# The second input projection reads x times both norm weights; one factor by token on its output tiles in place of two norm passes

### Which function is being tuned?

```python
    x = x + g2 * sqrelu_mlp(hl2, w_mlp1[i], w_mlp2[i])
    return rmsnorm(x, final_norm_w)
...
        hn = rms_norm(h, norm_mix_g[i])     # h is the result of the line above
        proj = hn @ w_in[i]                 # 2048 -> 3072 columns
        conv_a = proj[..., :D_CONV]
        conv_gate = proj[..., D_CONV:2 * D_CONV]
        ssm_u = proj[..., 2 * D_CONV:]
...
    h = h + y @ w_out[i]                    # h itself, with the first norm only, goes on
```

### What does the change do?

The weights of both norms are multiplied once into `core.gain`. During the last layer of the MLP, one tile behind it, ScalarE rounds x times that product, VectorE takes the rest, ScalarE squares x (plain, and times the first norm's weight) and GpSimd adds the squares. The stage `norm_first` is gone. In `in2`, TensorE makes the token sums with three products by ones or by EPS; ScalarE and VectorE make from them one factor by token, 1 / sqrt(mean of gained squares + EPS * (mean of plain squares + EPS)), by which VectorE multiplies each of the 24 output tiles. VectorE also puts the first norm on x, one tile behind each of output tiles 4 to 19.

```diff
+class SplitBeside(Beside):
+    def issue(self, pool):
+        for n in range(1, KD):
+            self.done["squared"].wait(pool, n + 1)
+            if n > 1:
+                self.done["summed"].wait(pool, n - 1)
+            for j, total in enumerate(self.sums):
+                so_far = self.squares[:, 0, j] if n == 1 else total
+                ins = pool.tensor_tensor(total, so_far, self.squares[:, n % 2, j], ALU.add)
+            ins.then_inc(self.done["summed"].sem, 1)
+
+    def round(self, act, n):
+        core, x, zero = self.core, self.core.x[:, n, :], self.core.small[:, ZERO_COL:ZERO_COL + 1]
+        self.done["grown"].wait(act, n + 1)
+        act.activation(self.parts[:, n, 0, :], x, ACT.Identity, bias=zero,
+                       scale=self.gains[0][:, n:n + 1]).then_inc(self.done["rounded"].sem, 1)
+        if n == 0:
+            self.room(act)
+        if n >= 2:
+            self.done["summed"].wait(act, max(n - 2, 1))
+        ins = act.activation(self.squares[:, n % 2, 0, :], x, ACT.Square)
+        if len(self.gains) > 1:
+            ins = act.activation(self.squares[:, n % 2, 1, :], x, ACT.Square, bias=zero, scale=self.gains[1][:, n:n + 1])
+        ins.then_inc(self.done["squared"].sem, 1)
+
+    def split(self, dve, n):
+        self.done["rounded"].wait(dve, n + 1)
+        dve.scalar_tensor_tensor(self.parts[:, n, 1, :], self.core.x[:, n, :], self.gains[0][:, n:n + 1],
+                                 self.parts[:, n, 0, :].bitcast(F32), ALU.mult, ALU.subtract)
+
+    def scalar(self, act, turns):       # at output tile n: tile n - 1 of x
+        if turns[0]:
+            self.round(act, turns[0] - 1)
+    def after_tile(self, dve, n):
+        if n:
+            self.split(dve, n - 1)
+    def last_scalar(self, act):
+        self.round(act, KD - 1)
+    def last_vector(self, dve):
+        self.split(dve, KD - 1)
+
+class LateNorms:
+    def ready(self, dve):
+        dve.memset(self.weight, EPS).then_inc(self.scaled.sem, 1)
+
+    def tensor(self, pe):
+        plain, gained = self.sums
+        both, first = self.total
+        pe.wait_ge(self.scaled.sem, self.scaled.base + 1)
+        pe.matmul(both, self.core.ones[:], gained, start=True, stop=False)
+        pe.matmul(both, self.weight, plain, start=False, stop=True).then_inc(self.summed.sem, 1)
+        pe.matmul(first, self.core.ones[:], plain, start=True, stop=True).then_inc(self.summed.sem, 1)
+
+    def scalar(self, act):
+        for n, (std, bias) in enumerate(((self.both, EPS_SQUARED_COL), (self.first, EPS_COL))):
+            act.wait_ge(self.summed.sem, self.summed.base + n + 1)
+            act.activation(std, self.total[n], ACT.Sqrt, bias=self.core.small[:, bias:bias + 1],
+                           scale=1.0 / D).then_inc(self.rooted.sem, 1)
+
+    def inverse(self, dve, n):
+        dve.wait_ge(self.rooted.sem, self.rooted.base + n + 1)
+        std = (self.both, self.first)[n]
+        if n == 0:
+            self.core.dve.step(dve, dve.reciprocal(std, std))
+        else:
+            dve.reciprocal(std, std).then_inc(self.scaled.sem, 1)
+            dve.wait_ge(self.scaled.sem, self.scaled.base + 2)
...
 def split_stage(core, src, dst, tiles):
...
+            dve.tensor_tensor(core.gain[:, 0:KD], core.prm["final1"], core.prm["norm_mix"], ALU.mult)
...
 def linear_stage(core, name, layers, next_w, loads=(), begin_next=True, squares_of=None, beside=None, late=None):
...
                         ins = dve.tensor_tensor(slot, slot, ps[:, s % 2 + 2 * j, 0:T], ALU.add)
+                        if layer.scale is not None:
+                            core.dve.step(dve, ins)
+                            if n == 0 and layer is layers[0]:
+                                late.inverse(dve, 0)
+                            ins = dve.tensor_tensor(slot, slot, layer.scale, ALU.mult)
                     ins.then_inc(core.summed, 1)
...
+            if late is not None:
+                late.tensor(pe)
...
-            down = [Layer("w_mlp2", KD, [hidden[:, c * KD:(c + 1) * KD]], finish=gated(core, 5, c == chunks - 1),
-                          first=c * 2 * KD, squares=c == chunks - 1, steps=3 if c == chunks - 1 else 0)
-                    for c in range(chunks)]
...
-    rms_stage(core, "norm_first", core.x, core.x, KD, core.prm["final1"], squares=core.squares,
-              sum_result=True)
+            split = SplitBeside(core, (core.gain[:, 0:KD], core.prm["final1"]), parts, turns.trig, sums, turns.all_saved)
+            down = [Layer("w_mlp2", KD, [hidden[:, c * KD:(c + 1) * KD]], first=c * 2 * KD,
+                          finish=gated(core, 5, grown=split.done["grown"].sem if c == chunks - 1 else None),
+                          own=split if c == chunks - 1 else None) for c in range(chunks)]
...
+class MixerInput(MixerSetup):
+    def after_tile(self, dve, n):
+        if n == 2:
+            self.late.inverse(dve, 1)
+        if 4 <= n < 4 + KD:
+            k = n - 4
+            x = self.core.x[:, k, :]
+            dve.scalar_tensor_tensor(x, x, self.core.prm["final1"][:, k:k + 1], self.first_rstd, ALU.mult, ALU.mult)
...
             linear_stage(core, "in2", [
-                Layer("w_in_2", HT, [parts], into=rows(0), source=h, norm=Norm(core.x, core.prm["norm_mix"])),
-                Layer("w_in_2", HT, [parts], first=2 * HT,
+                Layer("w_in_2", HT, [parts], into=rows(0), scale=scale),
+                Layer("w_in_2", HT, [parts], first=2 * HT, scale=scale,
                       shape=lambda act, n, slots: act.activation(slots[0], slots[0], ACT.Sigmoid),
                       finish=lambda dve, n, slots: dve.tensor_copy(proj[:, n + HT, :], slots[0])),
-                Layer("w_in_2", HT, [parts], first=4 * HT, into=rows(2)),
-            ], ("w_glu", 0), beside=MixerSetup(core, s5, sb3))
+                Layer("w_in_2", HT, [parts], first=4 * HT, into=rows(2), scale=scale),
+            ], ("w_glu", 0), beside=MixerInput(core, s5, sb3, late), late=late)
```

More of the change, by code:

```diff
@@ L53 @@
 MLP_TILES = 64
-EPS_COL, ZERO_COL, QUARTER_COL = 0, 1, 2
+EPS_COL, ZERO_COL, QUARTER_COL, EPS_SQUARED_COL = 0, 1, 2, 3
 CONV31 = 31
@@ L96, with __init__, wait @@
 class Signal:
-    def __init__(self, sem):
-        self.sem, self.base = sem, 0
+    def __init__(self, sem, base=0):
+        self.sem, self.base = sem, base
+    def wait(self, eng, n):
+        eng.wait_ge(self.sem, self.base + n)
 class Chain:
@@ L158, in __init__ @@
         self.hyena_signals = {n: self.sem(f"hyena_{n}") for n in ("turned", "token", "spectrum", "product", "result")}
+        self.spare = []
         self.dve = Chain(self.sem("vector_step"))
@@ L500, in after_tile, with __init__ @@
                               ALU.subtract)
+class SplitBeside(Beside):
+    def __init__(self, core, gains, parts, squares, sums, room=lambda act: None):
+        self.room = room
+        self.core, self.gains, self.parts, self.squares, self.sums = core, gains, parts, squares, sums
+        self.done = {n: core.spare.pop() for n in ("grown", "rounded", "squared", "summed")}
+    def issue(self, pool):
[34 more added lines that the diff above has]
+        self.split(dve, KD - 1)
@@ new lines, with __init__, over @@
+class LateNorms:
+    def __init__(self, core, sums, weight, first, both):
+        self.core, self.sums, self.weight, self.first, self.both = core, sums, weight, first, both
+        self.total = core.ps[:, NORM_BANK, 0:T], core.ps[:, NORM_BANK - 1, 0:T]
+        _, self.summed, self.rooted, self.scaled = core.norm_signals
+    def ready(self, dve):
[20 more added lines that the diff above has]
+            dve.wait_ge(self.scaled.sem, self.scaled.base + 2)
+    def over(self):
+        self.summed.base += 2
+        self.rooted.base += 2
+        self.scaled.base += 2
@@ L682, in _ @@
             dve.memset(core.ones[:], 1.0)
-            for col, value in ((EPS_COL, EPS), (ZERO_COL, 0.0), (QUARTER_COL, 0.25)):
+            for col, value in ((EPS_COL, EPS), (ZERO_COL, 0.0), (QUARTER_COL, 0.25), (EPS_SQUARED_COL, EPS * EPS)):
                 dve.memset(core.small[:, col:col + 1], value)
@@ L771, in __init__ @@
     def __init__(self, w, tiles, rhs, into=None, shape=None, finish=None, first=0, quarters=4, source=None, steps=0,
-                 squares=False, norm=None, ready=0):
+                 squares=False, norm=None, ready=0, own=None, scale=None):
         self.squares, self.norm, self.ready = squares, norm, ready
+        self.own, self.scale = own, scale
         self.w, self.tiles, self.rhs, self.into, self.shape, self.finish = w, tiles, rhs, into, shape, finish
@@ L788, in sum_tiles, with linear_stage @@
         half //= 2
-def linear_stage(core, name, layers, next_w, loads=(), begin_next=True, squares_of=None, beside=None):
+def linear_stage(core, name, layers, next_w, loads=(), begin_next=True, squares_of=None, beside=None, late=None):
     nc, ps = core.nc, core.ps
@@ L804, in linear_stage @@
```

(100 more changed lines are left out.)

### What did one profiled run look like?

One profiled execution on the slowest core, in us unless ns is written; L12 is line 12 of the kernel. 1 busy time (PEld: TensorE's weight loads), 2 busy tenths in 40 slices (PEclk: granted clock), 3 DMA queues, 4 the chain that ended last, 5 costly groups with the idle time before them and its releaser, 6 DMA issues. The chain is left out here.

```text
span 4078.7 us, 66391 instructions
## 1 busy us (share of the span) xinstructions
PE 3812.4 (93%) x22156; PEld 3152.5 (77%) x22156; DVE 2762.0 (68%) x5258; ACT 2093.3 (51%) x3913; POOL 248.2 (6%) x287
## 2 busy tenths in 40 slices
PE   7899997879999998996899998999879999999998
PEld 2567765768888887865788787888768888888887
DVE  3564346778886667786865575788786676666667
ACT  1443333456665554575454444555685555555554
POOL 4011100000000000041100000000000000000000
PEclk9999999989999999998999998999999999999999
DMA  9887660346776664531555454666417766666665
GB/s 349 291 306 252 248 226 1 114 152 212 213 216 192 187 188 148 174 115 49 177 173 184 145 162 142 212 215 207 150 49 221 224 206 188 190 188 188 190 185 160
DMA packets 204817, 753.75 MB, mean 185 GB/s; under 512 B 23859, under 2 KB 23892, under 8 KB 202708
## 3 DMA queue, kind: packets, MB, share of 16 engines
q1 hardware_dynamic: 176020, 647.07, 50.9%
q0 software_dynamic: 27168, 98.93, 6.8%
q10 hardware_dynamic: 1440, 5.24, 0.3%
HBM read 725.99 MB, written 25.17 MB: 184 GB/s over the span
## 5 line engine op out<-in xcount | busy, mean ns | idle before, releaser
L207 DVE TENSOR_TENSOR weights_lo<-ring,weights_hi 128x512 fp32r<-128x512 f32 x2240 | 1520.6, 693 | 969.1 <-ACT weights_hi L200 958.5
L200 ACT ACTIVATE weights_hi<-ring 128x512 fp32r<-128x512 f32 x2240 | 1399.0, 631 | 1397.7 <-PE ps L988 1335.6
L988 PE MATMUL ps<-expert_parts,weights_hi 128*128 128x512 f32 x4224 | 1459.9, 394 | 12.7 <-DVE expert_parts L946 7.5
L988 PE MATMUL ps<-expert_parts,weights_lo 128*128 128x256 f32 x4224 | 1141.5, 280 | 0.0
L988 PEld LDWEIGHTS ps<-expert_parts,weights_hi 128*128 128x128 f32 x4224 | 779.2, 189 | 174.7 <-issue 14.9
L988 PEld LDWEIGHTS ps<-expert_parts,weights_lo 128*128 128x128 f32 x4224 | 797.1, 189 | 21.5
L988 PE MATMUL ps<-mlp_parts,weights_hi 128*128 128x512 f32 x1024 | 354.2, 394 | 16.7 <-PEq L740 15.8
L988 PE MATMUL ps<-hidden,weights_hi 128*128 128x512 f32 x1024 | 351.5, 392 | 0.6 <-DVE weights_lo L207 0.6
L988 PE MATMUL ps<-mlp_parts,weights_lo 128*128 128x256 f32 x1024 | 277.1, 281 | 0.0
L988 PE MATMUL ps<-hidden,weights_lo 128*128 128x256 f32 x1024 | 275.9, 280 | 0.0
L988 PE MATMUL ps<-h_parts,weights_hi 128*128 128x512 f32 x704 | 266.1, 406 | 8.0 <-PEq L607 8.0
(11 more groups left out here) (499 smaller groups left out, 4987.9 us busy)
## 6 DMA issues: line engine op xcount, KB each, us to landing
ring<-in_w_mlp SPq DMA_DIRECT2D x256, 512.0 KB, 3.7
ring<-in_w_u SPq DMA_DIRECT2D x256, 512.0 KB, 4.2
ring<-in_w_v_tab SPq DMA_DIRECT2D x256, 512.0 KB, 3.8
ada_ring<-in_w_ada POOLq DMA_DIRECT2D x124, 512.0 KB, 6.5
ring<-in_w_mix SPq DMA_DIRECT2D x88, 512.0 KB, 5.4
ring<-in_w_out SPq DMA_DIRECT2D x64, 512.0 KB, 3.7
ada_ring<-in_w_ada SPq DMA_DIRECT2D x48, 512.0 KB, 7.1
ring<-in_w_in SPq DMA_DIRECT2D x48, 512.0 KB, 4.2
```

The source lines that it names most:

```text
L200: act.activation(core.hi[:, g % SLOTS], core.ring[:, slot, at:at + QUARTER], ACT.Copy).then_inc(core.rounded, 1)
L207: dve.tensor_tensor(core.lo[:, g % SLOTS], core.ring[:, slot, at:at + QUARTER], core.hi[:, g % SLOTS].bitcast(F32), ALU.subtract).then_inc ...
L988: mm = pe.matmul(out, part[:, g % SLOTS, k, :], moving, start=at == 0 and part is core.hi, stop=last and part is core.hi)
```

### How fast was the old version?

| | before |
|---|---|
| median of 3 runs | 4082.8 us (4076.86 to 4085.16) |
| span of the profiled execution | 4078.7 us |
| PE busy | 3812.4 us (93%) |
| DVE busy | 2762.0 us (68%) |
| ACT busy | 2093.3 us (51%) |
| POOL busy | 248.2 us (6%) |
| last product of the MLP starts | 1579.0 us from the span's start |
| first product of the projection `in2` starts | 1605.4 us |
| last product of `in2` starts | 1752.7 us |

### What was predicted before the run?

The prediction took TensorE to bound the kernel before and after (93% busy). Its terms summed as 17.2 + 2.1 - 5.5 = 13.8 us gained, so 4069 us, with a range of 4061 to 4078.

### What happened to the run time?

New time over old: 0.997, so close to no change.

| | before | after |
|---|---|---|
| median | 4080.6 us (4076.9 to 4085.2, 4 runs) | 4068.5 us (4063.4 to 4078.3, 4 runs) |
| ratio, 95% interval | | 0.997 (0.9958 to 0.9981) |
| span of the profiled execution | 4078.7 us | 4076.4 us |
| last MLP product to first projection product | 26.3 us | 9.2 us |
| MLP's first layer, first tile's copy to the last's | 351.2 us | 354.4 us |

The change made the kernel faster by 0.3%, 12.1 us between the medians; the interval is 8 to 17 us. The median of before counts a fourth run here; the three runs ahead of the prediction had 4082.8. The profiled execution of after was the longest of its four, 4078.3 us by the clock of the timed runs. Its excess lies far ahead of the change: the first block's input projection took 426.4 us in this trace and 415.5 in that of before, and 417.0 to 420.3 in five further traces.

A forecast was written before the change was run, and what follows sets the result against it.

The forecast's parts named there:

- 17.2 us from the path between the two products: Between last MLP product and first projection product: start at about 1588.2 instead of 1605.4, 17.2 us gained.
- 2.1 us from the first output tile: First projection output tile: 6.9 us instead of 9.0 with everything ready, another 2.1 us gained.
- 5.5 us lost in the projection: Projection beside MixerSetup's second part: about 7 us of new VectorE work where it has no room, 5.5 counted as lost.
- The step that equated the two kinds of work: Projection, about eight tiles beside MixerSetup: multiply (0.42 us) and pass over x (0.48 us) counted together as 0.9 us each.
- TensorE's dip to 7.4 of 11 us: Projection beside MixerSetup's second part: TensorE already drops to 7.4 while VectorE is busy 9.5 and 10.7 of 11 us.
- The MLP's last layer costs nothing.: MLP's last layer: stays bound by TensorE despite the added work, so no time is lost there.
- The forecast's strongest way to the other side: Whole projection: VectorE becomes the limit, 0.9 us in each of 24 tiles plus waits, about 4092 us; chance of slower 0.03.

### Why was the prediction right, and what it missed?

The measured 4068.5 us lie beside the forecast of 4069, and within its range of 4061 to 4078. How near is in part luck: the forecast took 13.8 us off a median of 4082.8 (three runs), which with a fourth run is 4080.6, so a start 2.2 us too high met a gain 1.7 us too large. The main cause of the outcome is the shorter path between the MLP and the second block's projection: from the last MLP product to the first projection product the kernel took 26.3 us before and 9.2 after. The terms, one by one:

- **17.2 us from the path between the two products.** Measured 17.1. Its parts held as well, and what they missed cancelled: TensorE starts 6.8 us behind the last MLP product, forecast 6.5, and the three products by ones take 2.4 us, forecast 2.7. Inside the 6.8 us, ScalarE's rounding and its square with a weight took 0.59 us each, not the 0.36 of a plain copy, GpSimd's last adds 0.72 each, not 0.8, and TensorE started 0.8 us behind the last of them, not 0.3.
- **Where these 17 us come from.** With the same rounding, squaring and splitting put behind the MLP instead of beside its last layer, the gap was 33.8 us and the kernel took 4092.9 us, 0.3% slower than before. So the gain is the work hidden under the MLP. That the common factor for both norms is what permits it follows from the formula, since the split then needs no root first; no run shows it apart.
- **2.1 us from the first output tile.** Measured 1.8 (9.0 to 7.2 us). TensorE starts at a granted clock of 0.50, that is 1.2 GHz, in both kernels, after idling 7.1 us in before and 6.4 in after. In before the first 4.0 us of the tile itself ran at 0.50. In after the grant is 0.50 from 1600.5 to 1603.0, over the products by ones, and 0.91 on average over the next 7 us, the first tile, so most of the slow time falls on the products by ones. The Trainium skill, "TensorE: Matmul & The Clock Gate", Part 1, describes these two levels and a clock that falls when TensorE idles; the trace agrees.
- **5.5 us lost in the projection, as new VectorE work where MixerSetup (the work for the mixers that VectorE does between the weight quarters) leaves it no room.** From the first tile's copy to the last's the loss was 5.1 us, 4.5 of them behind tiles 10 to 18, so the place was right. VectorE's new work made up about 4.3: 3.25 us came back without the multiply on output tiles 1 to 23, and 1.04 without the 16 passes over x; no run left out both. Another 0.7 came back with the activation parts at another address. The step that equated the two kinds of work failed: it gave each of eight tiles 0.9 us of load, but the passes over x cost a third of what the multiplies cost. Behind tiles 15 to 18 the step about holds. There TensorE waited 2.6 us for the rest of the weights, which VectorE makes, 1.7 without the passes and 1.3 without the multiply, against 0.8 before. Ahead of them it does not. The forecast took TensorE's dip to 7.4 of 11 us for a full VectorE, but there ScalarE waits at the sigmoid for VectorE's result and rounds no weights. The multiply lengthens that wait: at tile 10 it is 1.28 us instead of 0.82, at tile 11 5.79 instead of 5.33 (0.46 us lost behind each), and at tile 14 3.74 instead of 2.79 (0.90 lost behind it). Leaving out the passes over x gave nothing back behind tiles 10 and 11 and 0.07 us behind 14.
- **"The MLP's last layer costs nothing."** True: the second MLP layer, its four chunks together, takes 350.2 us from the first tile's copy to the last's in both. But the MLP's first layer, of which nothing was forecast, lost 3.2 us. The cause is the start address of its input. The change allocates the activation parts from the far end of the memory, where they start at byte 196576 of a partition; before, this layer's lay at 58144. With 192 unused bytes in between (start at 196384) the layer was back at 351.2 us. In the kernel before, with only these parts moved to 196576, it took 354.4 us. Where the layer writes its output is the same in the last two, so that is not the cause. This term was missing from the sum, and it is the sum's largest miss.

The traces thus give 19.0 us gained from the copy of the last MLP tile to that of the first projection tile, and 5.1 and 3.2 lost: 10.7 us net, where the forecast had 13.8 and the medians have 12.1 with an interval of 8 to 17. The stage of the mixers behind the projection was 3.0 us shorter in the trace of after, but with only the parts moved in the kernel before it was shorter as well (124.5 against 127.5 us), so this is not the change's. In the trace of before TensorE's clock fell to half in that stage while it was busy, in after it didn't. In before it had been busy for 2.2 of the 5.9 us from 1862.0 and then without a pause, at a grant of 1.00 until about 1869.4 (windows of before, then of after):

```profile
1869.40:1873.00 3.60, 3.60 (x11) 2.84 (x9) 0.00 (x0) 0.00 (x0) 0.00 (x0) 0.53 0.00 0
```

```profile
1869.40:1873.00 3.60, 3.35 (x16) 2.60 (x14) 0.00 (x0) 0.00 (x0) 0.00 (x0) 1.00 0.00 0
```

The same 16 products by ones took 5.41 us in the one and 3.72 in the other; with the work put behind the MLP, and also without the passes over x, they took 5.35, and in the three other traces 3.72. So single traces can differ by this alone.

The forecast's strongest way to the other side, VectorE as the limit of the whole projection and about 4092 us, did not occur (0.9 us in each of 24 tiles would be 21.6 us, so about 4085; the rest of that figure stood for waits that no row priced): tiles 4 to 9 took 5.61 us each with the new work, and 5.56 with the parts at the other address, where they had taken 5.57 before.

### What carries over to other kernels?

A norm by token commutes with the product that follows it. What that buys is not the saved operations but that rounding and splitting no longer wait for a sum over all features, so that they can run beside the stage ahead; put behind that stage, the same work made this kernel slower. Extra work on an engine costs by its place in the chain: a multiply that the next engine waits for cost 0.14 us a piece on average (3.25 us for 23), a pass of about the same length that no engine waits for 0.07 (1.04 us for 16). In most tiles either was free; where VectorE itself was the limit, both were paid for. When a change moves a tensor, compare the layers that read it, edited or not.

### What was not expected of the hardware?

The start address of the streamed operand changed the pace of TensorE by 0.9%, at a granted clock of 1.00 and with no wait. A tile of 16 pairs of products took 5.56 us with the parts at 58144 or 196384 bytes (both 32 past a multiple of 256), 5.57 at 111520 (160 past), and 5.61 at 196576 (224 past), in two kernels. All of these are legal starts: the Trainium skill, "SBUF — State Buffer", Operand start alignment, asks for a multiple of the element's size, which is 4 bytes here, and no run here tried one off it. Whether the grid is 128 or 256 bytes, or which address is best, was not tried.
